# Moving the eight key steps of the sample attention into the prompt attention's units

### What is the reference?

```python
xn = rmsnorm(h, norm1)
mq, mk, mv, mo, mi, mf, aq, ak, av, ga, gb = split_proj(xn, w_in)
hA, C, n, m = mlstm_branch(...)              # 4 heads of 256, recurrent state C
q, k, v = attn_qkv(aq, ak, av, pos)          # 12 heads of 128, with rope
# prompt: dilated_group_prompt(q, k, v) per group; sample, per group:
kf = concatenate([kbuf, k]); vf = concatenate([vbuf, v])
idx = Wb + arange(T)[:, None] - dil * arange(nw + 1)[None, :]
s = einsum('bthe,btjhe->bthj', q, kf[:, idx]) * E ** -0.5
p, l, lse = masked_softmax_stats(s, valid)
o = einsum('bthj,btjhe->bthe', p, vf[:, idx]) / l
# the three groups are combined by their lse; then
u = sigmoid(ga) * (hA @ w_pa) + sigmoid(gb) * (hB @ w_pb)
h = h + u @ w_o
h = h + moe(rmsnorm(h, norm2))               # 32 experts, top 4
h = h + (p @ w_ple) * sigmoid(rmsnorm(h, norm3) @ w_ple_gate)
```

### What does the change do?

The six transposes of the sample's queries and keys, the three masked query tiles (`qmask`) and all eight key steps go into the prompt attention's block. Each key step is cut in two: its 512-column part stands between the scores of a unit and the transposes of its weights, its two smaller parts between those transposes and the product with the values. Units 1 to 7 take one key step each, and unit 7 takes the eighth as well. Key tiles rotate through three places, the third (`kv2`) new and alive only in this block; the first two value tiles are loaded into `kv0` and `kv1` when their last keys are used. The scores of unit i+2 now stand ahead of the transposes of unit i, and the prompt attention's output tile in PSUM has one place, not two. In the merged stage DVE begins with the mask and the maximum of the sample attention's softmax, its exponential and transposes follow before head 0, and one value step stands at about every place where a key step stood. The arithmetic is the same.

```diff
     kv0, kv1 = sb(kvs, "kv0", [P, AH * NKEY]), sb(kvs, "kv1", [P, AH * NKEY])
+    sqk = sb(kvs, "sqk", [P, 6, P])
+    qmask = sb(kvs, "qmask", [P, 3, NB, P])
+    psA = pb(kvs, "psA", [P, 2, 512])
     s_kv = [sem(kvs, f"s_kv{i}") for i in range(4)]
+    s_used = sem(kvs, "s_kv_used")
+    s_t, s_te, s_qm = (sem(kvs, n) for n in ("s_trans", "s_trans_out", "s_qmask"))
+    kv2 = sb(ap, "kv2", [P, AH * NKEY])
+    KEYS = (kv0, kv1, kv2)
...
+    nmx, lsum, rl = (xspare[:, 8 * i:8 * i + 8] for i in range(3))
...
-    psS = pb(ap, "psS", [P, 2, 1024])
-    psO = pb(ap, "psO", [P, 2, 512])
+    psS = (pb(ap, "psS0", [P, 512]), pb(ap, "psS1", [P, 1024]))
+    psO = pb(ap, "psO", [P, 512])
+    SEGS = ((0, 0, 0, 1, 0), (1, 0, 1, 4, 1), (0, P, 5, 2, 2))
...
-            for i, kv in enumerate((kv0, kv1)):
-                sp.dma_start(kv[:, :], KT_cache[i].rearrange("d h k -> d (h k)")).then_inc(s_kv[i], 16)
+            for b in range(NB):
+                if b == 2:
+                    sp.wait_ge(s_cb, 16)
+                if b >= 3:
+                    sp.wait_ge(s_used, b - 2)
+                sp.dma_start(KEYS[b % 3][:, :], KT_cache[b].rearrange("d h k -> d (h k)")).then_inc(s_kv[b % 3], 16)
+            for b in range(2):
+                sp.wait_ge(s_used, 7 + b)
+                sp.dma_start(KEYS[b][:, :], VK[b].rearrange("k t n -> k (t n)")).then_inc(s_kv[b], 16)
 
...
+            def key_part(b, seg):
+                if seg == 1:
+                    pe.wait_ge(s_kv[b % 3], 16 * (b // 3 + 1))
+                bank, at, t0, nt, g = SEGS[seg]
+                pe.wait_ge(s_qm, 2 + g)
+                keys = KEYS[b % 3][:, :].rearrange("p (h k) -> p h k", h=AH)
+                for j in range(AH):
+                    last = pe.matmul(psA[32 * j:32 * j + 32, bank, at:at + nt * P], qmask[:, g, b, 32 * j:32 * j + 32],
+                                     keys[:, j, t0 * P:(t0 + nt) * P], start=(b == 0 and bank == 1), stop=(b == NB - 1),
+                                     skip_group_check=True)
+                if seg == 2:
+                    last.then_inc(s_used, 1)
+
+            sample_turned(0)
             for hd in range(12):
+                if hd == 2:
+                    pe.wait_ge(s_te, 1)
+                    sample_turned(1)
...
+            def turned_weights(i):
                 hs, jt = UNITS[i]
                 pe.wait_ge(s_pn, i + 1)
...
-                if i + 2 < len(UNITS):
-                    scores(i + 2)
...
+            def values(i):
+                hs, jt = UNITS[i]
                 pe.wait_ge(s_pe, i + 1)
-                if i >= 2:
-                    pe.wait_ge(s_oe, i - 1)
+                if i >= 1:
+                    pe.wait_ge(s_oe, i)
                 for g in range(3):
                     for s in range(jt + 1):
                         a = g * WIDE[jt] + s * P
-                        last = pe.matmul(psO[:, i % 2, 0:P], za[:, s, 2 * AW + (4 * g + hs) * AD:2 * AW + (4 * g + hs + 1) * AD],
+                        last = pe.matmul(psO[:, 0:P], za[:, s, 2 * AW + (4 * g + hs) * AD:2 * AW + (4 * g + hs + 1) * AD],
                                          pT[:, i % 2, a:a + P], start=(g == 0 and s == 0), stop=(g == 2 and s == jt))
                 last.then_inc(s_ov, 1)
 
             scores(0)
             scores(1)
             for i in range(len(UNITS)):
+                if i + 2 < len(UNITS):
+                    scores(i + 2)
+                if i >= 1:
+                    key_part(i - 1, 1)
+                if i == 7:
+                    key_part(7, 1)
+                turned_weights(i)
+                if i >= 1:
+                    key_part(i - 1, 0)
+                    key_part(i - 1, 2)
+                if i == 7:
+                    key_part(7, 0)
+                    key_part(7, 2)
                 values(i)
...
+            def queries(g):
+                dve.wait_ge(s_te, 1)
+                dve.tensor_tensor(qmask[:, g, :, :], sqk[:, g, :].unsqueeze(1).to_broadcast([P, NB, P]),
+                                  CBc("bcol").rearrange("p (b f) -> p b f", b=NB), ALU.mult).then_inc(s_qm, 1)
+
+            sample_out(0)
             dve.wait_ge(s_stored, stored_prompt)
...
+                    sample_out(1)
+                if hd == 5:
+                    dve.memset(psA[:, 0, 0:3 * P], 0.0).then_inc(s_qm, 1)
...
+            queries(0)
             masked(0)
             masked(1)
+            queries(1)
             for i in range(len(UNITS)):
+                if i == 1:
+                    queries(2)
...
                     sp.dma_start(place, CT[i, :, j:j + heads].rearrange("p h k v -> p (h k v)")).then_inc(s_ct[i % 4], 16)
                     j += heads
 
+            def value_tile(b):
+                if b >= 4:
+                    sp.wait_ge(s_used, NB + b - 3)
+                sp.dma_start(KV[b % 4], VK[b].rearrange("k t n -> k (t n)")).then_inc(s_kv[b % 4], 16)
+
             sp.wait_ge(s_stored, n_stored[0])
-            for i in range(2, 2 * NB):
-                if i >= 4:
-                    sp.wait_ge(s_used, i - 3)
-                src = KT_cache[i].rearrange("d h k -> d (h k)") if i < NB else VK[i - NB].rearrange("k t n -> k (t n)")
-                sp.dma_start(KV[i % 4], src).then_inc(s_kv[i % 4], 16)
-                if i == 9:
-                    state_tile(0)
-                if i == 11:
-                    sp.wait_ge(s_new, 1)
-                    sp.wait_ge(s_qm, 4)
-                    sp.dma_start(nrow, n_rows).then_inc(s_ld, 16)
-                    sp.dma_start(ntok, n_tok).then_inc(s_ld, 16)
-                    state_tile(1)
-                    sp.wait_ge(s_nm, 1)
-                    state_tile(2)
+            value_tile(2)
+            value_tile(3)
+            state_tile(0)
+            value_tile(4)
+            value_tile(5)
+            state_tile(1)
+            sp.wait_ge(s_nm, 1)
+            state_tile(2)
+            sp.wait_ge(s_new, 1)
+            sp.wait_ge(s_rowd, 1)
+            sp.dma_start(nrow, n_rows).then_inc(s_ld, 16)
+            sp.dma_start(ntok, n_tok).then_inc(s_ld, 16)
+            value_tile(6)
+            value_tile(7)
             sp.wait_ge(s_mtse, MH)
             sp.wait_ge(s_wk, 2 * MH)
             state_tile(3)
...
+            for g in range(3):
+                last = pe.matmul(psA2[:, g * P:(g + 1) * P], sqk[:, g, :], sqk[:, 3 + g, :], start=True, stop=True)
+            last.then_inc(s_new, 1)
             trans_q(0)
-            pe.wait_ge(s_te, 2)
-            for g in range(3):
-                last = pe.matmul(psA[:, 2, g * P:(g + 1) * P], sqk[:, g, :], sqk[:, 3 + g, :], start=True, stop=True)
-            last.then_inc(s_new, 1)
             trans_k(0)
-            pe.wait_ge(s_qm, 4)
-            key_scores(0)
-            key_scores(1)
+            pe.wait_ge(s_ex, 1)
+            for n in range(10):
+                last = pe.transpose(psA3[n // 4][:, (n % 4) * P:(n % 4 + 1) * P], ssS[:, n * P:(n + 1) * P], ident)
+                if n % 4 == 3 or n == 9:
+                    last.then_inc(s_pt, 1)
             columns()
             head_scores(0)
             head_maxima(0, 0)
-            key_scores(2)
+            pe.wait_ge(s_pe, 3)
+            key_values(0)
             head_state(0, 1)
             trans_q(1)
-            key_scores(3)
+            key_values(1)
             head_out(0)
             trans_k(1)
-            key_scores(4)
-            key_scores(5)
+            key_values(2)
             head_scores(1)
             head_maxima(1, 1)
-            key_scores(6)
+            key_values(3)
             head_state(1, 2)
             trans_q(2)
             head_out(1)
             trans_k(2)
-            key_scores(7)
+            key_values(4)
             head_state(2, 2)
             head_scores(2)
-
-            pe.wait_ge(s_ex, 1)
-            for n in range(10):
-                last = pe.transpose(psA[:, n // 4, (n % 4) * P:(n % 4 + 1) * P], ssS[:, n * P:(n + 1) * P], ident)
-                if n % 4 == 3 or n == 9:
-                    last.then_inc(s_pt, 1)
             head_maxima(2, 3)
             trans_q(3)
-            pe.wait_ge(s_pe, 3)
-            key_values(0)
-            key_values(1)
+            key_values(5)
             head_out(2)
             trans_k(3)
-            key_values(2)
-            key_values(3)
             head_scores(3)
             head_maxima(3, 3)
-            key_values(4)
+            key_values(6)
             head_state(3, 4)
             head_out(3)
             pe.wait_ge(s_mtse, MH)
             for n in range(4):
                 last = pe.transpose(psTR[:, n * P:(n + 1) * P], zw[:, n // 2, (n % 2) * P:(n % 2 + 1) * P], ident)
             last.then_inc(s_mt, 1)
-            key_values(5)
+            key_values(7)
             pe.wait_ge(s_mte, MH + 1)
             pe.wait_ge(s_w_, MH)
             pe.wait_ge(s_hh, 2 * MH)
...
             evac_q(0)
+            act.wait_ge(s_nm, 1)
```

(98 more changed lines are left out.)

### What did one profiled run look like?

The page is one execution under the profiler, slowest core; times in us unless marked ns, Lnnn a source line. Parts: engine busy times, 40 slices in busy tenths (PEclk is TensorE's granted clock), DMA queues, the critical chain, the costliest instruction groups (busy, mean ns, idle before and its releaser), DMA issues. The chain is left out here.

```text
span 1555.5 us, 20164 instructions
## 1 busy us (share of the span) xinstructions
PE 1457.7 (94%) x8083; PEld 692.7 (45%) x8083; DVE 640.2 (41%) x1041; ACT 217.2 (14%) x395; POOL 0.3 (0%) x5
## 2 busy tenths in 40 slices
PE   6999999968879999999999999999999999999976
PEld 4777777655644433333333333333333333333333
DVE  5555566354356323333333333333333233233243
ACT  3101100131200111111111111111011011011022
POOL 0000000000000000000000000000000000000000
PEclk9999999999989999999999999999999999999988
DMA  5899999729999958999999999999999999999940
GB/s 193 341 371 373 381 376 378 296 96 388 419 414 411 396 198 351 409 429 428 429 428 428 429 429 428 429 429 428 429 428 429 429 429 428 429 429 428 429 202 31
DMA packets 49120, 584.10 MB, mean 376 GB/s; under 512 B 6124, under 2 KB 8656, under 8 KB 12208
## 3 DMA queue, kind: packets, MB, share of 16 engines
q1 hardware_dynamic: 46760, 573.93, 88.8%
q10 hardware_dynamic: 2312, 9.48, 1.5%
HBM read 569.71 MB, written 67.80 MB: 410 GB/s over the span
## 5 line engine op out<-in xcount | busy, mean ns | idle before, releaser
L1905 PE MATMUL eG<-ring,hBT 128*64 128x512 f32 x1008 | 262.6, 599 | 2.4 <-DMA ring<-w 2.4
L1905 PE MATMUL eL<-ring,hBT 128*64 128x512 f32 x1008 | 259.0, 592 | 0.0
L1947 PE MATMUL eY<-ring,hBT 128*64 128x512 f32 x1024 | 233.9, 598 | 22.0 <-ACT hBT L1987 22.0
L2056 DVE SCALAR_TENSOR_TENSOR h<-eS,rgg,h 128x512 f32<-128x512 f32 (+1 forms) x192 | 135.0, 743 | 208.9 <-PE eS L1931 205.1
L2029 DVE TENSOR_SCALAR xT<-eG 128x512 f32<-128x512 f32 x32 | 22.1, 692 | 301.8 <-PE eL L1905 301.8
L1905 PEld LDWEIGHTS eL<-ring,hBT 128*64 128x64 f32 x1008 | 72.4, 137 | 143.9 <-issue 143.9
L433 PE MATMUL psT<-whi,xhi 128*128 128x512 f32 x336 | 136.0, 405 | 0.0
L1947 PEld LDWEIGHTS eY<-ring,hBT 128*64 128x64 f32 x1024 | 67.9, 136 | 144.5 <-issue 114.9
L433 PE MATMUL psT<-wlo,xhi 128*128 128x512 f32 x336 | 131.7, 392 | 0.0
L433 PE MATMUL psT<-whi,xlo 128*128 128x512 f32 x336 | 130.8, 389 | 0.0
L1905 PEld LDWEIGHTS eG<-ring,hBT 128*64 128x64 f32 x1008 | 66.1, 136 | 129.8 <-issue 119.5
(11 more groups left out here) (424 smaller groups left out, 1267.5 us busy)
## 6 DMA issues: line engine op xcount, KB each, us to landing
ring<-w SPq DMA_DIRECT2D x190, 2048.0 KB, 19.0
wraw<-w_in SPq DMA_DIRECT2D x42, 1024.0 KB, 8.3
k_s<-cache_k SPq DMA_DIRECT2D x8, 2040.0 KB, 12.6
v_s<-cache_v SPq DMA_DIRECT2D x8, 2040.0 KB, 13.2
ring<-CT ACTq DMA_DIRECT2D x8, 1024.0 KB, 11.4
C_s<-ring SPq DMA_DIRECT2D x8, 1024.0 KB, 16.1
k_s<-cache_k SPq DMA_DIRECT2D x4, 2032.0 KB, 11.5
v_s<-cache_v SPq DMA_DIRECT2D x4, 2032.0 KB, 12.3
```

What stands on the lines that cost most here:

```text
L1905: last = pe.matmul(ps[64 * hh:64 * hh + 64, :], xgT[:, k % 4, (k // 4) * CAP:(k // 4 + 1) * CAP], src[:, c, col:col + 512], start=False, s ...
L1947: last = pe.matmul(pY[64 * hh:64 * hh + 64, :], acT[:, k % 4, (k // 4) * CAP:(k // 4 + 1) * CAP], ring[:, c, col:col + 512], start=False, ...
L2056: dve.scalar_tensor_tensor(out=x, in0=pSc[c][0:R, :], scalar=rgg[0:R, t:t + 1], in1=x, op0=ALU.mult, op1=ALU.add).then_inc(S["acc"], 1)
```

### What were the times without the change?

| | before |
|---|---|
| median of 3 runs | 1562.01 us (1559.85 to 1562.86) |
| profiled execution, its own time | 1557.24 us |
| span of the profile | 1555.5 us |
| TensorE busy | 1457.7 us, 94% |
| DVE busy | 640.2 us, 41% |
| ACT busy | 217.2 us, 14% |
| moved by DMA | 584.10 MB, mean 376 GB/s |
| granted TensorE clock, mean | 0.985 |

### Did it help?

The kernel needs nearly the same time, 0.21% more.

| | before | after |
|---|---|---|
| median of 20 runs | 1561.88 us (1558.66 to 1564.28) | 1565.22 us (1558.38 to 1570.03) |
| ratio to before | 1 | 1.0021, 95% interval 1.0013 to 1.0030 |
| profiled execution | 1557.24 us | 1563.74 us |
| TensorE's granted clock, mean | 0.985 | 0.979 |

The kernel became 0.21% slower, 3.3 us, where 11 us less had been forecast. The two profiles differ by 6.5 us, because the profiled execution of the kernel before happened to take 4.6 us less than its median and that of the changed kernel 1.5 us less. Lengths of stages read from single profiles therefore carry an error of some microseconds; the ratios come from many executions and carry the interval beside them. The median of the kernel before is now that of 20 runs.

A forecast was written before the change was run, and what follows sets the result against it. It took the merged stage as limited by DMA (share 1.00) and TensorE, the prompt attention as having idle DMA and waiting for DVE's weights. 23 us leave, 12 come back, 11 us net: 1551 us, range 1541 to 1558.

The forecast's parts named there:

- the forecast's sum: Whole kernel: some 23 us leave the merged stage, 12 us come back, so 11 us less.
- Both waits for loads in the merged stage, 9.5 us, should vanish: Merged stage: six key tiles, 27 us of DMA, move into idle DMA time; waits of 4.97 and 4.49 us vanish.
- The prompt attention was to be 6 us longer: Prompt attention: 13 us of key work into about 1.2 us idle per unit, plus a masked query tile: 6 us longer.
- the way to slower that the forecast had named: Prompt attention: three places too few, units wait for key tiles, 20 us growth, bare heads: about 1566 us; slower 0.05.
- Some 23 us were to leave the merged stage and 6 to come back, 17 net: Merged stage: waits 9.5, path about 10, start perhaps 4 us leave; 6 return as less TensorE work covers DVE/ACT chains.
- The start of the merged stage was to lose perhaps 4 us more: Merged stage's start: 3.5 us of masked queries leave; softmax and transposes go inside the wait; perhaps 4 us less.
- "Slower": Whole kernel: outcome slower, chance 0.05, beside 0.87 for faster by over 0.2% and 0.08 for within 0.2%.

### Why was the prediction wrong?

The forecast was 1551 us (1541 to 1558) and faster with a chance of 0.87; measured were 1565.22 us against 1561.88, a ratio of 1.0021.

**The main cause.** The change did what it was meant to do, and paid for it with two new waits for loads and with TensorE's clock. Neither had a term in the forecast's sum: that is the step that failed. Taking the two waits away (m_rows issued early, the eighth key tile not loaded) brought the ratio from 1.0021 to 0.9956, 10 us. Filling TensorE's idle gaps as well with products of no use brought it to 0.9899, another 9 us, and the mean clock of the executions from 0.981 to 0.985 up to 0.989 to 0.991. The kernel before wins 0.24%, 3.7 us, when its own gaps are filled. With both kernels filled and the two waits out of the way the change is worth 0.9899 / 0.9976 = 0.9923, 12 us give or take 3, and 11 had been forecast. So of the 14.2 us between forecast and measurement the two waits, with the slow clock behind the wait for the key tile, are about 10 us and the rest of the clock about 5 us net, to within a few microseconds.

**Both waits for loads in the merged stage, 9.5 us, should vanish: right, but only for those two.** The 4.97 us for a value tile and the 4.49 us for w_pa are gone, and the DMA share of the merged stage fell from 1.00 to 0.76. What failed is that no new waits were looked for outside the key tiles. The first value tiles are now issued at the end of the prompt attention, ahead of the load of m_rows. That load of 0.1 KB reached VectorE 8.2 us after its issue, VectorE waited 3.94 us and TensorE 4.14 us. With the load issued some 59 us earlier the kernel was 0.22%, 3.4 us, shorter. The Trainium skill, "DMA: Bandwidth & Descriptors", section "Queues, rings and completion order", says that each DMA engine consumes the descriptors of a ring in their order; the traces agree as far as they go, with 8.2 us behind two tiles and no wait in the kernel before, where the load was issued at idle DMA engines.

**The prompt attention was to be 6 us longer: it became 13.6 us longer.** The steady units came out as reckoned: two take 9.40 us against 7.91, 0.75 us more per unit. The rest is at the ends. Behind a 3.03 us wait the first unit ran at a clock of 0.57 and took 7.2 us, where before it took 3.2; with that wait filled it took 4.3 us at full clock, so about 3 us of it are the clock and 1 us the work that now stands in it. Unit 7, which takes two key steps, waited 2.96 us for the last tile and ran at a clock of 0.72 behind it. This is the way to slower that the forecast had named, that three places for key tiles are too few, in a mild form: the fourth tile could only be asked for at 329.72 us, when the first key step was over (the DMA share had been 0.55 from 320 to 328 us), and the last five tiles then took until 357.26, 5.5 us each. The last was issued at 348.52 us, when its place was free, and landed 8.7 us later, while a unit takes 4.7 us. That way was priced at 20 us; without the last load the stage was 4.8 us shorter, and with m_rows already early that load was worth 0.9999 - 0.9956 = 0.43%.

**Some 23 us were to leave the merged stage and 6 to come back, 17 net: 5.2 us left it.** The work was judged rightly, since with the two waits off and the gaps filled the stage took 82.2 us against 98.9 before. What had no term in the sum is the granted clock. The key steps had been more than work: they kept TensorE busy while VectorE and ScalarE worked through the gates and the softmax. With them gone it stood idle for 3.00 and 4.14 us at the start and 2.45 us before head 3, and behind each it ran at half clock, 1.2 instead of 2.4 GHz: one value step took 3.21 us instead of 1.74, and the mean clock of the stage fell from 0.93 to 0.83. Filling the gaps at the start alone was worth 0.28% on the mean: of ten executions four took 1551.1 to 1553.7 us at a mean clock of 0.986 to 0.988 and six 1557.4 to 1559.4 us at 0.982 or 0.983. The Trainium skill, "TensorE: Matmul & The Clock Gate", section "HAM oscillation — how this bites in real kernels", describes idle waits that bring the clock down, so that the work behind each starts slow; by that rule the waits should have been priced as idle time plus slow work, and the changed kernel's trace agrees with 3.21 against 1.74 us, though a gap of the same 2.45 us left the clock at 1.00 in another trace.

**The start of the merged stage was to lose perhaps 4 us more: it became longer.** The masked queries' 3.5 us did leave, but the stage's first 10.9 us before the row products became 12.2 us. With m_rows early they are 8.2 us (364.13 to 372.31), 2.7 us less than before, so the term was 1.3 us too large and the rest was the load.

**"Slower" was given a chance of 0.05.** Its mechanism was named and was partly what happened, but no price was put on the clock behind a wait, and the small load beside the key tiles was not looked for.

What stays open: the share of the first unit's half clock in the whole time (filling it made the prompt attention 1.4 us shorter in one trace and the kernel by nothing that the interval shows), why the clock falls in some executions and not in others of the same kernel, and a fourth place for keys, which was not tried. The tile was left out instead, which also takes 1.84 MB of traffic away, so how much of the 10 us a kernel that computes the right result could win back is not shown beyond the 3.4 us of the early m_rows.

### What carries over to other kernels?

Work that seems to wait for its data in a crowded stage may be what keeps TensorE's clock up there: before moving it, price every idle gap that it leaves, as the gap plus, at worst, the work behind it at half clock. When large loads are issued earlier, look at what small loads stand behind them in the same queue, and issue those first. A rotation of buffers is judged at its ends: the first reload starts when the first buffer is used up, and the unit that takes two steps needs its second tile a unit early (here it waited 2.96 us).

### What did the runs show of the hardware?

Useless products of TensorE in its idle time made the kernel 0.28% (start of the merged stage) and, at all four places with the two loads out of the way, 0.57% faster. The kernel before won 0.24% in the same way. Most of the gaps filled in its prompt attention were only 1.1 to 1.2 us long, once in each unit of 4 us; which of its filled gaps the gain came from was not measured. The same gap did not always cost the same: behind 2.45 us before head 3 the clock was 0.63 from 425 to 432 us in the changed kernel and 1.00 from 420 to 425 us in the kernel with the start filled, where the gap was as long. Across executions of one kernel the mean clock and the time go together: with the start filled 0.986 to 0.988 at 1551.1 to 1553.7 us, and 0.982 or 0.983 at 1557.4 to 1559.4 us.
